# Expert blocks of 64 tokens in plain f32, with experts sorted by count on chip

**Profiler page.** The page is one execution under the profiler, slowest core; times in us unless marked ns, Lnnn a source line. Parts: engine busy times, 40 slices in busy tenths (PEclk is TensorE's granted clock), DMA queues, the critical chain, the costliest instruction groups (busy, mean ns, idle before and its releaser), DMA issues. The chain is left out here.

```text
span 3984.4 us, 53126 instructions
## 1 busy us (share of the span) xinstructions
PE 3570.6 (90%) x18991; PEld 2777.6 (70%) x18991; DVE 2429.7 (61%) x3047; ACT 1549.1 (39%) x1977; POOL 229.4 (6%) x421
## 2 busy tenths in 40 slices
PE   7999995899999598785999996998899989779997
PEld 4535674788888487564888885876687768558876
DVE  2126654788888623655888886544655575355554
ACT  2004642677777302634777774012210021121101
POOL 0000110111111100001111111000000000000000
PEclk9999997999999799997999997998899988989999
DMA  7075913999997324007999994220332255013321
GB/s 265 35 278 138 248 42 115 350 366 388 373 366 287 127 75 96 1 22 260 351 361 366 365 365 154 97 69 22 95 97 93 63 86 82 24 48 100 98 92 53
DMA packets 390766, 688.59 MB, mean 173 GB/s; under 512 B 63508, under 2 KB 261985, under 8 KB 384359
## 3 DMA queue, kind: packets, MB, share of 16 engines
q1 hardware_dynamic: 368972, 655.55, 49.7%
q0 software_dynamic: 21024, 30.86, 2.2%
q10 hardware_dynamic: 627, 0.24, 0.0%
HBM read 661.74 MB, written 70.52 MB: 184 GB/s over the span
## 5 line engine op out<-in xcount | busy, mean ns | idle before, releaser
L2131 DVE TENSOR_TENSOR moe0b_w_lo<-moe_raw,moe0b_w_hi 128x2048 fp32r<-128x2048 f32 x118 | 264.5, 2289 | 60.4 <-ACT moe0b_w_hi L2035 57.7
L2131 DVE TENSOR_TENSOR moe1b_w_lo<-moe_raw,moe1b_w_hi 128x2048 fp32r<-128x2048 f32 x112 | 251.1, 2288 | 58.1 <-ACT moe1b_w_hi L2035 55.7
L2035 ACT ACTIVATE moe0b_w_hi<-moe_raw 128x2048 fp32r<-128x2048 f32 x118 | 218.9, 1922 | 26.2 <-PEq L1514 26.2
L2035 ACT ACTIVATE moe1b_w_hi<-moe_raw 128x2048 fp32r<-128x2048 f32 x112 | 207.9, 1922 | 21.5 <-PEq L1514 21.5
L556 ACT ACTIVATE ln_squares<-all_x 128x512 f32<-128x512 f32 x32 | 19.3, 632 | 371.7 <-DVE all_x L606 371.7
L1938 PE MATMUL moe0b_gate_ps<-moe0b_w_hi,moe0b_feats_hi 128*128 128x512 f32 x264 | 110.4, 418 | 9.8 <-DVE moe0b_feats_lo L2137 5.7
L1938 PE MATMUL moe1b_gate_ps<-moe1b_w_hi,moe1b_feats_hi 128*128 128x512 f32 x256 | 107.0, 418 | 9.8 <-DVE moe1b_feats_lo L2137 5.7
L2131 DVE TENSOR_TENSOR moe0b_w_lo<-all_h,moe0b_w_hi 128x2048 fp32r<-128x2048 f32 x48 | 107.2, 2287 | 1.5 <-PE moe0b_up_ps L1938 1.5
L2131 DVE TENSOR_TENSOR moe1b_w_lo<-all_h,moe1b_w_hi 128x2048 fp32r<-128x2048 f32 x48 | 107.2, 2286 | 1.3 <-PE moe1b_up_ps L1938 1.3
L1938 PE MATMUL moe0b_gate_ps<-moe0b_w_lo,moe0b_feats_hi 128*128 128x512 f32 x264 | 104.1, 394 | 0.0
L1938 PE MATMUL moe0b_up_ps<-moe0b_w_hi,moe0b_feats_hi 128*128 128x512 f32 x264 | 104.0, 394 | 0.0
(11 more groups left out here) (669 smaller groups left out, 10222.5 us busy)
## 6 DMA issues: line engine op xcount, KB each, us to landing
moe_raw<-in_moe_w_gate SPq DMA_DIRECT2D x166, 512.0 KB
moe_raw<-in_moe_w_up SPq DMA_DIRECT2D x166, 512.0 KB
all_h<-in_moe_w_down SPq DMA_DIRECT2D x128, 512.0 KB
moe_raw<-in_moe_w_down SPq DMA_DIRECT2D x128, 512.0 KB
all_ahead<-in_ffn_w_up SPq DMA_DIRECT2D x88, 512.0 KB, 5.1
all_ahead<-in_moe_w_gate SPq DMA_DIRECT2D x62, 512.0 KB
all_ahead<-in_moe_w_up SPq DMA_DIRECT2D x62, 512.0 KB
y_rows<-all_zero SPq DMA_DIRECT2D x43, 512.0 KB, 6.7
```

Of the source, the lines that this page charges most:

```text
L2035: A_.activation(w_hi[r % HIGH][:], raw[slot][:], ACT.Copy).then_inc(rounded, 1)
L2131: V.tensor_tensor(w_lo[r % SPLIT][:], raw[r % RAW][:], w_hi[r % HIGH][:].bitcast(F32), ALU.subtract).then_inc(split, 1)
```

**Starting point.**

| | before |
|---|---|
| median of 3 runs | 3979.01 us |
| profiled execution, span | 3984.4 us |
| PE busy | 3570.6 us (90%) |
| DVE busy | 2429.7 us (61%) |
| ACT busy | 1549.1 us (39%) |
| POOL busy | 229.4 us (6%) |
| DMA moved | 688.59 MB, mean 173 GB/s |

**Reference program.**

```python
D_MODEL, SEQ, CTX_LEN, DEPTH = 1024, 512, 256, 2
N_GROUPS, EXPERTS_PER_GROUP, N_EXPERTS, TOP_K, D_EXPERT = 4, 8, 32, 2, 512

def hier_moe(h, w_rg, b_rg, w_re, b_re, w_gate, w_up, w_down):
    pg = softmax(h @ w_rg + b_rg)              # choose one of 4 groups
    g_sel = argmax(pg); p_gsel = pg[g_sel]
    le = (h @ w_re + b_re).reshape(n, 4, 8)[g_sel]
    top_p, top_i = top_k(softmax(le), 2)       # two experts of that group
    gate_w = p_gsel * top_p / sum(top_p)
    experts = g_sel * 8 + top_i
    # tokens are sorted by expert into blocks; for a block xb of expert e:
    #   (silu(xb @ w_gate[e]) * (xb @ w_up[e])) @ w_down[e]
    # and each token adds its two rows, weighted by gate_w
```

**Modification.** Blocks hold 64 tokens instead of 128. The high and low parts are gone: the PE multiplies the f32 weights straight from the ring. Gate and up (and the two halves of down's result) go to two column tiles, output partitions 0 to 63 and 64 to 127. `route` counts each expert's tokens, sorts the experts by count on VectorE, and the stage visits them in that order of rank: experts 0 and 1 always first, the ten highest ranks twice in layer 0 (eight in layer 1), the first sorted rank a third time in layer 0. That makes 43 visits in layer 0 and 40 in layer 1; an expert's pieces stay in the ring for all its visits. The ring has 18 pieces of 1 MB. The pieces of experts 0 and 1 and the routing weights start before the norm stage that precedes the expert stage; five more pieces start once the order is known. Results leave through an indirect DMA of half rows. Blocks beyond the visits run, as before, in a loop that loads the weights again, now of up to 23 turns in layer 0.

```diff
-SLOTS = 128
+SLOTS = 64
...
+FIXED = 2
+PIECES, WIDE_PIECES = 6, 4
+class ExpertPlan:
+    RING = 18
+    OWN = 13
+    def __init__(self, n_tok):
+        self.doubles, self.third = (10, 1) if n_tok == TOK else (8, 0)
+        self.extra = (2 * n_tok - 2) // SLOTS
+        self.main = N_EXPERTS + self.doubles + self.third
...
+        for rank in ranks:
+            self.visits.append(Visit(rank, 0, rank))
+            if rank < self.doubles:
+                self.visits.append(Visit(rank, 1, N_EXPERTS + rank))
+            if self.third and rank == FIXED:
+                self.visits.append(Visit(rank, 2, N_EXPERTS + self.doubles))
...
+class ExpertWeights:
+    def load(self, sp, slot, e, k, into):
+        if k < WIDE_PIECES:
+            name, part, rows = ("moe_w_gate", "moe_w_up")[k % 2], k // 2, DC
+        else:
+            name, part, rows = "moe_w_down", k - WIDE_PIECES, EC
+        source = self.A[name][self.l, bass.ds(e, 1)].rearrange("a (p c) n -> p (a c n)", c=rows)
+        sp.dma_start(self.raw[slot], source[:, part * PIECE:(part + 1) * PIECE]).then_inc(into, 16)
...
+class RouteInputs:
+    def start(self, sp):
+        sp.dma_start(self.w_route[:, :, 0:N_GROUPS], rows_of(self.A["moe_w_rg"][self.l])).then_inc(self.w_in, 16)
...
+        for n in range(FIXED * PIECES):
+            self.weights.fetch(sp, n, self.plan.order[n][0])
...
+        norm_stage(nc, P, f"ffn{l}", modulate_jobs(P, l, 1, spans), 0, ahead=inputs, squares_in=P.ahead)
...
+                    sp.wait_ge(order_ready, 1)
+                    for n in range(AHEAD, plan.RING - 1):
...
+                        weights.fetch(sp, n, e)
...
+                    link(V.scalar_tensor_tensor(key[:], counts, float(E), inputs.tie[:], ALU.mult, ALU.add))
+                    link(V.tensor_tensor(larger, key[:].unsqueeze(1).to_broadcast([PART, E, E]),
+                                         key[:].unsqueeze(2).to_broadcast([PART, E, E]), ALU.is_gt))
+                    link(V.tensor_reduce(place_of[:], larger, AX.X, ALU.add))
+                    link(V.scalar_tensor_tensor(match[:], place_of[0:E, :], inputs.number[0:E, :], count[0:E, 0:E], ALU.is_equal, ALU.mult))
+                    link(V.tensor_reduce(order_f[:], match[:], AX.X, ALU.add))
+                    V.tensor_copy(order[:], order_f[:]).then_inc(order_ready, 1)
...
+                def wide_half(n, gate, up, h):
+                    for c in range(4 * h, 4 * h + 4):
+                        at = slice((c % 4) * D_EXPERT, (c % 4 + 1) * D_EXPERT)
+                        nc.tensor.matmul(wide_ps[n][LOW, :], feats[n][:, c, :], gate[:, at], start=c == 0, stop=c == DC - 1)
+                        last = nc.tensor.matmul(wide_ps[n][HIGH, :], feats[n][:, c, :], up[:, at], start=c == 0, stop=c == DC - 1)
+                    return last
+                def down_half(n, rows, j):
+                    for c in range(2 * j, 2 * j + 2):
+                        at = (c % 2) * D
+                        nc.tensor.matmul(result_ps[n][LOW, :], columns[n][:, c, :], rows[:, at:at + BANK], start=c == 0, stop=c == EC - 1)
+                        last = nc.tensor.matmul(result_ps[n][HIGH, :], columns[n][:, c, :], rows[:, at + BANK:at + D], start=c == 0, stop=c == EC - 1)
+                    return last
...
+                    for n in range(plan.RING - 1, len(plan.order)):
...
+                        if n >= plan.RING:
+                            sp.wait_ge(used, plan.freed[plan.order[n - plan.RING]])
+                        weights.fetch(sp, n, e)
...
+                    for s in range(N):
+                        if s:
+                            hidden_rows(s - 1)
+                        wide(s)
+                        if s + 1 < N:
+                            rows(s + 1)
+                        if s:
+                            down(s - 1)
```

More of the change, by code:

```diff
@@ L520, in norm_stage @@
         cols = [slice(a, b) for a, b in zip(at, at[1:])]
-        squares = [sb(f"squares{n}", [PART, C, j.n]) for n, j in enumerate(jobs)]
+        squares = [squares_in[:, :, 0:j.n] if squares_in is not None and n == len(jobs) - 1 else sb(f"squares{n}", [PART, C, j.n])
+                   for n, j in enumerate(jobs)]
         root = sb("root", [PART, n_tok // QUADS])
@@ L1438, in out_stage, with __init__ @@
     split_stage(nc, P, tag, o, slabs, products, first, engines=("dve",))
-def extra_blocks(n_tok):
-    return (2 * n_tok - 2) // SLOTS
-BLOCKS_MAX = N_EXPERTS + extra_blocks(TOK)
-UNUSED = float(1 << 20)
-def expert_stage(nc, A, K, P, l, first_tok):
+FIXED = 2
+PIECES, WIDE_PIECES = 6, 4
+PIECE = 4 * D_EXPERT
+class Visit:
+    def __init__(self, rank, turn, number):
+        self.rank, self.turn, self.number = rank, turn, number
+class ExpertPlan:
[5 more added lines that the diff above has]
+        self.main = N_EXPERTS + self.doubles + self.third
+        self.blocks = self.main + self.extra
+        self.most = -(-n_tok // SLOTS)
+        heavy, light = list(range(FIXED, self.doubles)), list(range(self.doubles, N_EXPERTS))
+        ranks = list(range(FIXED))
+        for n, rank in enumerate(heavy):
+            ranks += light[(2 * n) * len(light) // (2 * len(heavy)):(2 * n + 1) * len(light) // (2 * len(heavy))]
+            ranks.append(rank)
+            ranks += light[(2 * n + 1) * len(light) // (2 * len(heavy)):(2 * n + 2) * len(light) // (2 * len(heavy))]
+        self.visits = []
+        for rank in ranks:
[4 more added lines that the diff above has]
+                self.visits.append(Visit(rank, 2, N_EXPERTS + self.doubles))
+        self.count = len(self.visits)
+        phases = []
+        for s in range(self.count + 1):
+            if s < self.count:
+                phases += [("wide", s, h) for h in range(2)]
+            if s:
+                phases += [("down", s - 1, j) for j in range(2)]
+        self.order, self.freed, self.done = [], {}, {}
+        for n, (what, s, part) in enumerate(phases):
+            rank = self.visits[s].rank
+            for k in ((2 * part, 2 * part + 1) if what == "wide" else (WIDE_PIECES + part,)):
+                if (rank, k) not in self.freed:
+                    self.order.append((rank, k))
+                self.freed[rank, k] = n + 1
+            self.done[what, s, part] = n + 1
+        self.at = {piece: n for n, piece in enumerate(self.order)}
@@ new lines, with __init__, fetch, wait @@
+BLOCKS_MAX = ExpertPlan(TOK).blocks
+Y_ROWS = -(-BLOCKS_MAX * SLOTS // PART) * PART
+UNUSED = float(1 << 20)
+class ExpertWeights:
+    def __init__(self, nc, A, P, l, plan, sb, sem):
+        self.nc, self.A, self.l, self.plan = nc, A, l, plan
+        self.raw = [sb(f"raw{n}", [PART, PIECE])[:] for n in range(plan.OWN - 1)]
+        self.raw += [P.h[:].rearrange("p c n -> p (c n)")[:, n * PIECE:(n + 1) * PIECE] for n in range(3)]
+        self.raw += [P.ahead[:].rearrange("p c n -> p (c n)")[:, n * PIECE:(n + 1) * PIECE] for n in range(2)]
+        self.late = sb("late", [PART, PIECE])[:]
+        self.raw.append(self.late)
+        self.raw_in = [sem(f"raw_in{n}") for n in range(plan.RING)]
+    def load(self, sp, slot, e, k, into):
[5 more added lines that the diff above has]
+        sp.dma_start(self.raw[slot], source[:, part * PIECE:(part + 1) * PIECE]).then_inc(into, 16)
+    def fetch(self, sp, n, e):
+        slot = n % self.plan.RING
+        self.load(sp, slot, e, self.plan.order[n][1], self.raw_in[slot])
+    def wait(self, pe, rank, k):
+        n = self.plan.at[rank, k]
+        pe.wait_ge(self.raw_in[n % self.plan.RING], 16 * (n // self.plan.RING + 1))
+    def piece(self, rank, k):
+        return self.raw[self.plan.at[rank, k] % self.plan.RING]
@@ L1456, in expert_stage @@
+def expert_stage(nc, A, K, P, l, first_tok, spans):
     n_tok = TOK - first_tok
     NT = n_tok // PART
-    EXTRA = extra_blocks(n_tok)
-    BLOCKS = N_EXPERTS + EXTRA
-    LOGITS = N_GROUPS + N_EXPERTS
+    plan = ExpertPlan(n_tok)
+    EXTRA, BLOCKS, MAIN, N = plan.extra, plan.blocks, plan.main, plan.count
+    AHEAD = FIXED * PIECES
+    LOGITS = RouteInputs.LOGITS
     tag = f"moe{l}"
@@ L1463, in expert_stage @@
         sb, _, sem = scope(nc, ctx, tag)
[L1464 to L1471, removed]
+        weights = ExpertWeights(nc, A, P, l, plan, sb, sem)
+        inputs = RouteInputs(A, K, l, plan, weights, sb, sem)
+        raw = weights.raw
+        slot_token = sb("slot_token", [PART, BLOCKS], I32)
         row_of = sb("row_of", [PART, NT, 2], I32)
@@ L1485, in expert_stage @@
[L1485 to L1511, removed]
+        order = sb("order", [N_EXPERTS, 1], I32)
+        half_rows = sb("half_rows", [PART, BLOCKS], I32)
@@ L1634, in _ @@
                 def _(pool):
-                    nc.gpsimd.memset(rows_in[:], 0.0).then_inc(rows_zeroed, 1)
-                    pool.wait_ge(consts_in, 6 * 16)
+                    for rows in rows_in:
+                        nc.gpsimd.memset(rows[:], 0.0).then_inc(rows_zeroed, 1)
```

(173 more changed lines are left out.)

626 lines of the change are left out of this document (173 added, 453 removed).

**Forecast.** The prediction took the DMA alone to bound both expert stages, saving 75 and 70 us, with the removed routing-weight wait about offset by sort and empty turns: 3979 - 145, near 3834 us; predicted 3832 us, range 3770 to 3895.

**Outcome.** Run time went down by 2.8%.

The changed kernel takes 3870.19 us (median of 4 runs, 3862.76 to 3877.37) against 3980.62 us before (4 runs, 3978.57 to 3983.18): a ratio of 0.9719, with a 95% interval of 0.9704 to 0.9735, or 110 us less. The forecast was 3832 us, 148 us less.

What follows compares the result with a forecast made beforehand.

Steps and rivals of the forecast that it cites:

- the two 64-column tiles run side by side: Expert stages: gate and up (or down's halves) run together, making a visit 12 pairs of about 0.47 us plus transposes.
- The price of plain f32: PE in the expert stages: 0.44 us per 128x512 f32 matmul (41.9/96), so a visit takes near 7 us.
- The DMA alone is left as the bound: Expert stages: visits need only 300 us (layer 0) and 280 us (layer 1), so the weight stream sets the time.
- the 502 us forecast: Layer 1's expert loop bounded by DMA: 492 us of transfers at 390 GB/s plus some 10 us.
- that term of the sum: DMA time of the expert stages: 505 and 492 us at 390 GB/s, plus some 10 us each for first slot and last visit.
- the 70 us forecast: Layer 1's expert stage: 70 us saved, from 572 us before the change.
- the forecast loop: Layer 0's expert stage: 505 us of DMA plus some 10 us, against 590 us before; 75 us saved.
- the wait for the routing weights: Before the expert work in layer 0: this 13.5 us wait goes away.
- The sort and the "empty turns of the longer extra loop": Routing and end of the expert stages: these added costs give back about the 13.5 us gained from the routing-weight wait.
- The way to a slower kernel: Expert stages: PE at low clock, tiles not overlapping, 0.83 us per matmul, 20 us per visit, about 4470 us; slower: chance 0.07.

**Why the time fell by 110 us and not by 148.**

The main cause of the measured gain is that PE (TensorE), which set the pace of both expert loops before, has less to do. A loop is the stretch of a layer from the first product of an expert to the last copy of a result. Before, 32 experts of 17.9 us were 572 us of the 588.5 us that the loop of layer 1 took; with half of the weight bytes left out it took 588.4 us, so no byte of it was waited for. After, 40 visits of 12.2 us make 488 us of it; with half of the bytes left out the loop took 492.4 us with PE busy for 490.84 us, and with all of them 517.6 us. The loops of layers 0 and 1 fell by 59.8 and 70.9 us, and the parts around them took 16.8 us back. The bytes were halved in layer 1 alone; for layer 0 the cause rests on PE, busy for 598.42 of 605.5 us of its loop before and for 530.59 of 545.7 us after.

After the change PE and the DMA hold the loop in turn. In the first 90.5 us of layer 1's loop PE was busy for 90.06 us at a DMA share of 0.72; in 400 us behind them (from 1900 us on) the stream ran at 405 GB/s with a share of 1.02, and PE was busy for 381.61 us and waited for weights in between.

Point by point:

- That the two 64-column tiles run side by side was right. The trace shows both starting at 807.57 us and again at 808.05 us, and with the order of the matmuls changed so that one tile ran alone for a while, four single passes took 1.77 us, 0.44 us each, as long as a pair. The Trainium skill says the same in "TensorEngine Tiling (Array Packing)", section "Key Properties": different tiles can load and multiply in parallel; the trace agrees.
- The price of plain f32 was wrong, and this is the step that failed. The prediction divided a group's busy time by its count, 41.9 us by 96, and took 0.44 us for a matmul. The count is of passes: the trace after has 16 records per visit where the program has 8 matmuls. A matmul of 512 columns costs 0.86 us at a granted clock of 1.00, and a visit 12.2 us instead of near 7. The Trainium skill, in "FP8 and Floating Point Precision", section "TensorE Precision Notes", has four passes through the array for true FP32; the price here agrees, though the profile has two records for it, since 0.86 us is 3.7 times the 0.23 us at which the high and low matmuls of the kernel before followed each other at the end of its loop (1304.47 to 1304.93 us for two).
- "The DMA alone is left as the bound" followed from that price and fell with it. The DMA adds 25 us to PE's 492 us in layer 1. With a third of the work of the eight second visits the loop was 500.2 us, which is the 502 us forecast for a loop that only the DMA bounds; so that term of the sum, 390 GB/s and 10 us of ends, was well sized as a whole (in that run 53.7 us passed at 280 GB/s and the next 440 us at 402), and what was missed is a bound of the other engine almost as high.
- That the forecast came near is in part luck. Priced by what the passes cost, the visits alone need 525 and 488 us, and this happens to lie beside the 515 and 502 us that the forecast took for the DMA. In layer 1 the 70 us forecast match the 70.9 us measured only because both loops were some 16 us longer than the forecast had them: 588.5 instead of 572 us before, 517.6 instead of 502 us after.
- In layer 0 the forecast loop was 515 us and the measured one 546.2 us; the loop before was 606.0 us and not 590, so 59.8 us were saved instead of 75. 43 visits at 12.2 us are 525 us there, and PE waited 14 us for weights; the other 7 us were not traced to a row. In the first 88.6 us the DMA moved only 223 GB/s at a share of 0.59, with PE busy for 88.21 us: the ring, full at the start, gave its slots back slowly. The visits do not follow the ranks as the section on the change has it: after experts 0 and 1, with two visits each, come rank 10 with one and rank 2 with three, and so on, ranks with several visits spread among those with one. That this order is what slows the start is argued from the program; no run changed it.
- What the wait for the routing weights would give, put at 13.5 us in layer 0, was mis-sized. Most of that wait was the norm stage that precedes; the first routing matmul came 3.9 us earlier after the norm's first sum than before. Against it stood a new wait of 11.7 us: the stores of the token rows queued behind 12 MB of weights, ScalarE waited for the stores and VectorE for ScalarE. With the early pieces moved behind those stores that wait was 1.7 us. The kernel then took 3866.02 us, which the intervals do not tell from 3870.19 us, so the early start of these pieces gained nothing that shows.
- The sort and the "empty turns of the longer extra loop" were to cost about those 13.5 us. The stage's end alone grew by 8.3 us in layer 0, with 23 turns instead of 10, and by 4.6 us in layer 1, with 15 instead of 7; what the sort cost was not taken apart. In layer 0 GpSimd issues the last result at 1258.43 us and the first fetch of the mix only at 1269.38 us:

```profile
1258.43 0.99 POOL L2007 DMA_INDIRECT y_rows<-moe0b_result,moe_half_rows  x1 [3.76 <-ACT moe0b_result L2131]
1269.38 0.99 POOL L2036 DMA_INDIRECT moe_raw<-y_rows,moe_row_of  x1 [9.97 <-issue]
```

  That store had landed after 2.3 us. The gap of 9.97 us is 6.40 us in layer 1, so 8 more turns take 3.57 us, about 0.45 us each, an estimate from these two gaps. In the kernel before the same fetch waited for a store instead, the last one, which SyncE issued:

```profile
1312.41 0.99 POOL L1921 DMA_INDIRECT moe_raw<-y_rows,moe_row_of  x1 [28.26 <-DMA y_rows<-moe0b_result]
```

  In that program GpSimd's turns stand ahead of the wait for that store, so, as the program reads, they lay hidden behind the last expert's work. Now GpSimd itself issues the last store, and its turns stand behind it. No run left the turns out.
- The way to a slower kernel, PE at the low clock with its tiles in turn, did not come: the granted clock was 0.99 in both loops, the level of 2.4 GHz, with PE busy for 97% and 96% of them. Its price of 0.83 us for a matmul at the low clock was also that of one record: in the first 2.6 us of the loop of layer 0, at a granted clock of 0.50 after PE had waited, passes followed each other at 0.85 us, so two such passes are 1.7 us.
- The larger DMA rate is a consequence more than a cause. With the old 512 KB transfers put back the kernel took 3894.71 us, some 24 us more, and in the steady stretches the stream still made 392 to 398 GB/s.

Not tried: a shorter extra loop, its turns ahead of the last store, and an order of visits that frees the first slots sooner.

**What to carry to other kernels.**

Before a busy time is divided by a count, count the instructions in the program: a plain f32 matmul stands twice in these records, and its price is that of both. An engine and a DMA that both look full were told apart here by halving one of them: half the bytes left the old loop at 588 us and showed who held whom. When one bound is lowered, work out the other engine's floor with the same care, because here the two lay 8 us apart (492 and 500 us).

**What the hardware showed that was not expected.**

- The two column tiles are served from one program with a lead. With the matmuls reordered, so that eight passes for the lower tile stand ahead of eight for the upper in the program, the upper tile's first pass began at 913.24 us beside the lower's fifth, before three that precede it in the program (913.66 us and later). The reordering cost 2 us per visit of 12.2, not the 10 that tiles in strict turn would (24 more passes of 0.43 us). The Trainium skill, in "TensorE: Matmul & The Clock Gate", section "The mechanism", has matmuls start strictly in program order; here the starts of two tiles are out of it, and the measurement decides.
- A DMA share near 1.0 says that work is queued, not that the path is at its limit: in layer 1 of the kernel before it was 0.98 to 0.99 at 357 to 366 GB/s while PE set the pace, and after the change it was 1.02 at 398 to 411 GB/s.
